# A two-layer conditioned decoder trunk: where the next layer's adaLN modulation is summed inside the mixers

## What was changed

The eight blocks are split into a group of four where all eight stood, a group of two in place of the eight identity products behind the first masks of the RWKV systems, and a group of two in place of the six identity products ahead of the state products. Each group ends in a row tile of its own (`nextr[0..2]`, in banks 6, 3 and 6), which ScalarE copies out. The three row tiles are added and turned in one step: six products with the identity, three accumulated into each half of bank 3, behind the first `u` product; ScalarE then copies `nextmod` out. The counts on the semaphore `next_handed` follow.

```diff
--- before.py
+++ after.py
@@ -202,7 +202,7 @@
         t1, t2, t3 = (pT[:, 3 * i:3 * i + 3, 1:T + 1] for i in range(3))
         lorin = pT[:, 9, 1:T + 1]
         sigx = pT[:, 10, 1:T + 1]
-        modr, nextr = L1[:, 0, :], L1[:, 1, :]
+        modr, nextr = L1[:, 0, :], (L1[:, 1, :], L1[:, 2, :], L1[:, 0, :])
         modsum = scratch[:, PT + 11 * T:PT + 11 * T + 4 * D]
         early = scratch[:, PT + 11 * T:PT + 11 * T + 16 * D].rearrange("p (q n) -> p q n", q=4)
         nextsum = hT.rearrange("p k t -> p (k t)")
@@ -529,7 +529,7 @@
                 return last
 
             act.wait_ge(S["next_handed"], 1)
-            copy(nextr, bank[1][:, 0:T], "next_handed")
+            copy(nextr[0], bank[1][:, 0:T], "next_handed")
             act.wait_ge(S["next_handed"], 3)
             turned_sums(3, 0, 2, nextmod).then_inc(S["next_handed"], 1)
             with act.Fori(0, L) as l:
@@ -602,10 +602,8 @@
                 copy(modr, bank[7][:, 0:T], "mod_handed")
                 act.wait_ge(S["mod_handed"], 3)
                 turned_sums(7, T, 4, modv[:, 16:48]).then_inc(S["mod_handed"], 1)
-                act.wait_ge(S["next_handed"], l * 4 + 5)
-                copy(nextr, bank[6][:, 0:T], "next_handed")
-                act.wait_ge(S["next_handed"], l * 4 + 7)
-                turned_sums(6, T, 2, nextmod).then_inc(S["next_handed"], 1)
+                act.wait_ge(S["next_handed"], l * 8 + 5)
+                copy(nextr[0], bank[6][:, 0:T], "next_handed")
 
                 for n in range(NT):
                     act.wait_ge(S["vret_full"], n + 1)
@@ -621,11 +619,18 @@
                 nc.scalar.activation(sh[:, 6:9, :], pT[:, RG:RG + 3, 1:T + 1], ACT.Tanh, scale=0.5)\
                     .then_inc(S["gate_tanh"], 1)
 
+                act.wait_ge(S["next_handed"], l * 8 + 7)
+                copy(nextr[1], bank[3][:, 0:T], "next_handed")
+                act.wait_ge(S["next_handed"], l * 8 + 9)
+                copy(nextr[2], bank[6][:, 0:T], "next_handed")
                 for n in range(NT):
                     act.wait_ge(S["x_full"], n + 1)
                     copy(xsb, bank[(4, 7)[n]][:, 0:384], "x_copied")
                     act.wait_ge(S["u_full"], n + 1)
                     copy(utok[:, n, :], bank[(5, 4)[n]][:, 0:384], "u_copied")
+                    if n == 0:
+                        act.wait_ge(S["next_handed"], l * 8 + 11)
+                        turned_sums(3, 0, 2, nextmod).then_inc(S["next_handed"], 1)
                 for n in range(NT):
                     act.wait_ge(S["y_full"], n + 1)
                     copy(t2[:, :, n * P:n * P + P], bank[n][:, 0:384].rearrange("p (c t) -> p c t", c=C), "y_copied")
@@ -768,7 +773,7 @@
                 dve.wait_ge(S["round_chain"], l * 3 + 1)
                 v.tensor_scalar(small[:, 8:14], pcol[:, w0:w0 + 6], 0.5, None, ALU.mult)
                 v.tensor_scalar(small[:, 14:17], pcol[:, ka:ka + 3], -1.0, 1.0, ALU.mult, ALU.add)
-                dve.wait_ge(S["next_handed"], l * 4 + 4)
+                dve.wait_ge(S["next_handed"], l * 8 + 4)
                 tell(v.tensor_tensor(modv[:, 0:16], nextmod, pcol[:, b0:b0 + 16], ALU.add), "round_chain")
                 dve.wait_ge(S["round_chain"], l * 3 + 2)
                 tell(gains(0), "round_chain")
@@ -1265,7 +1270,20 @@
 
             sum_rows(nextsum, 2, 1).then_inc(S["next_handed"], 1)
             pe.wait_ge(S["next_handed"], 2)
-            turn_sums(3, 0, nextr).then_inc(S["next_handed"], 1)
+            turn_sums(3, 0, nextr[0]).then_inc(S["next_handed"], 1)
+
+            def next_rows(l, ks, b):
+
+                for k in ks:
+                    w = mix_wait(pe, l, "next", k)
+                    for i in range(2):
+                        for j in range(4):
+                            last = mm(bank[b][ROW_TILE * j:ROW_TILE * j + ROW_TILE, 0:T],
+                                      crow[:, k, ROW_TILE - 1 - i:2 * ROW_TILE - 1 - i],
+                                      w[:, D * i + T * j:D * i + T * j + T], k == ks[0] and i == 0, True,
+                                      skip_group_check=True)
+                    last.then_inc(mix_used, 1)
+                mm(bank[b][:, T:T + P], K("ident"), K("ident")).then_inc(S["next_handed"], 1)
 
             def turn_rows():
 
@@ -1336,19 +1354,7 @@
                     last.then_inc(S["rot_full"], 1)
                 pe.wait_ge(S["mod_handed"], 2)
                 turn_sums(7, T, modr).then_inc(S["mod_handed"], 1)
-                for k in range(8):
-                    w = mix_wait(pe, l, "next", k)
-                    for i in range(2):
-                        for j in range(4):
-                            last = mm(bank[6][ROW_TILE * j:ROW_TILE * j + ROW_TILE, 0:T],
-                                      crow[:, k, ROW_TILE - 1 - i:2 * ROW_TILE - 1 - i],
-                                      w[:, D * i + T * j:D * i + T * j + T], k == 0 and i == 0, True,
-                                      skip_group_check=True)
-                    last.then_inc(mix_used, 1)
-                mm(bank[6][:, T:T + P], K("ident"), K("ident")).then_inc(S["next_handed"], 1)
-                pe.wait_ge(S["next_handed"], l * 4 + 6)
-                pe.sem_inc(S["sync_steps"], 1)
-                turn_sums(6, T, nextr).then_inc(S["next_handed"], 1)
+                next_rows(l, range(0, 4), 6)
                 pe.wait_ge(S["rotated"], 1)
                 pe.wait_ge(S["bonus_ready"], 1)
                 pe.wait_ge(S["btok_copied"], 2)
@@ -1370,7 +1376,7 @@
                         last = turn(bank[4 + n][:, c * P:c * P + P], pTv[:, RV + c, n * P:n * P + P])
                     last.then_inc(S["vret_full"], 1)
                 pe.wait_ge(S["bonus_ready"], 1)
-                pe.wait_ge(S["next_handed"], l * 4 + 8)
+                pe.wait_ge(S["next_handed"], l * 8 + 6)
                 pe.sem_inc(S["sync_steps"], 1)
                 for c in range(C):
                     last = turn(bank[6][:, c * P:c * P + P], pTv[:, RK + c, 0:P])
@@ -1434,7 +1440,9 @@
                         last.then_inc(S["t_full"], 1)
 
                 pe.wait_ge(S["mab_kept"], 4)
-                keep_busy(0, 8)
+                next_rows(l, range(4, 6), 3)
+                pe.wait_ge(S["next_handed"], l * 8 + 8)
+                pe.sem_inc(S["sync_steps"], 1)
                 with pe.Fori(0, 5) as lv:
                     level(lv, False)
                 level(5, True)
@@ -1446,7 +1454,7 @@
                             pe.wait_ge(S["m_kept"], g + 1)
                         inner(lhs, rhs, 0, 0, g, b + g).then_inc(S["m_full"], 1)
                 pe.wait_ge(S["m_kept"], 8)
-                keep_busy(4, 6)
+                next_rows(l, range(6, 8), 6)
                 pe.wait_ge(S["m_kept"], 12)
 
                 for n in range(NT):
@@ -1467,6 +1475,14 @@
                         last = mm(bank[(5, 4)[n]][:, 64 * h:64 * h + 64], sysTT[:, 3 * (2 * n + h % 2) + h // 2, :],
                                   xsb[:, 64 * h:64 * h + 64])
                     last.then_inc(S["u_full"], 1)
+                    if n == 0:
+                        pe.wait_ge(S["next_handed"], l * 8 + 10)
+                        pe.sem_inc(S["sync_steps"], 1)
+                        for j in range(2):
+                            for r in range(3):
+                                last = mm(bank[3][:, P * j:P * j + P], nextr[r][:, j * P:j * P + P], K("ident"),
+                                          r == 0, r == 2)
+                        last.then_inc(S["next_handed"], 1)
                     pe.wait_ge(S["u_copied"], n + 1)
                     if n == 0:
                         for c in range(C):
```

## The computation

```python
D_MODEL, SEQ, DEPTH = 1024, 256, 2        # batch 1
def reference(x, c, ...):
    mod = jnp.einsum('bd,ldm->lbm', jax.nn.silu(c), w_ada) + b_ada[:, None, :]
    for l in range(DEPTH):
        shift1, scale1, gate1, shift2, scale2, gate2 = jnp.split(mod[l][:, None, :], 6, axis=-1)
        h = rms_norm(x, norm1_g[l]) * (1.0 + scale1) + shift1
        p = h @ w_in[l]
        y_rwkv = rwkv7_mixer(p[..., :RWKV_COLS], ...)      # a recurrence over tokens, 6 heads of 64
        y_ret = retention_mixer(p[..., RWKV_COLS:RWKV_COLS + RET_COLS])   # rotary, chunks of 128
        y_pool = pool_mixer(p[..., RWKV_COLS + RET_COLS:], ...)
        mixed = jnp.concatenate([y_rwkv, y_ret, y_pool], -1) @ w_out[l]
        x = x + gate1 * mixed
        h = rms_norm(x, norm2_g[l]) * (1.0 + scale2) + shift2
        x = x + gate2 * moe_ffn(h, ...)                    # 64 experts, top 8, one shared expert
    return rms_norm(x, final_g)
```

## Where the time went without the edit

| | |
|---|---|
| time, median of 3 runs | 1753.55 us (1751.4 to 1755.18) |
| the profiled execution's own time | 1749.04 us |
| its span in the profile | 1747.2 us |
| granted TensorE clock over the span | 0.98 |
| TensorE busy | 1649.4 us (94%) |
| VectorE, ScalarE, GpSimd busy | 575.0, 377.8, 19.5 us |
| chain that ended last, by engine | PE 86%, DMA 5%, ACT 3%, DVE 3% |
| mean DMA rate over the span | 302 GB/s |

### Its profile

How to read it: one execution, slowest core, us unless ns; L and a number is a source line. 1 busy time by engine, 2 the same in 40 slices (tenths; PEclk the granted TensorE clock), 3 DMA queues, 4 the chain that set the end, 5 groups by cost and what they waited for, 6 DMA issues and landing times.

```text
span 1747.2 us, 29136 instructions
## 1 busy us (share of the span) xinstructions
PE 1649.4 (94%) x11884; PEld 1208.6 (69%) x11884; DVE 575.0 (33%) x1109; ACT 377.8 (22%) x711; POOL 19.5 (1%) x26
## 2 busy tenths in 40 slices
PE   4998999999999999999989989999999999999998
PEld 3786988766666666666558869887666666666665
DVE  6583866111111111111135838652111111111113
ACT  2032012222222222222121310031222222222222
POOL 0002000000000000000000020000000000000000
PEclk7999999999999999999999999999999999999998
DMA  9987001899999999994768880018999999999952
GB/s 386 379 289 256 1 1 59 351 417 416 417 405 392 399 394 397 393 400 197 265 242 323 289 283 2 1 49 328 417 416 417 412 386 398 390 404 395 399 227 97
DMA packets 128484, 528.17 MB, mean 302 GB/s; under 512 B 11350, under 2 KB 51228, under 8 KB 86812
## 3 DMA queue, kind: packets, MB, share of 16 engines
q1 hardware_dynamic: 124240, 525.47, 76.6%
q10 hardware_dynamic: 4172, 1.68, 0.4%
HBM read 526.07 MB, written 1.05 MB: 302 GB/s over the span
## 4 chain that ended last, share of the span: by engine, by line
PE 86%; DMA 5%; ACT 3%; DVE 3%; issue 1%; ACTq 1%; SPq 0%; PEld 0%; DVEq 0%; PEldq 0%
PE bank L1212 85%; ACT scratch L497 3%; DMA ring<-in_w_in 2%; DMA con<-in_consts 2%; PE bank L1215 1%; DVE scratch L939 1%; DMA ring<-in_w_ada 1%; DMA ring<-in_we_up 1%; ACTq L540 0%; ACT hT L520 0%; DVE scratch L960 0%; DVE scratch L957 0%; DVE scratch L958 0%; ACTq L482 0%; DVE rstd L1195 0%
## 5 line engine op out<-in xcount | busy, mean ns | idle before, releaser
L1212 PE MATMUL bank<-scratch 128*64 128x256 f32 (+6 forms) x4104 | 517.0, 376 | 13.5 <-ACT scratch L497 5.9
L1212 PEld LDWEIGHTS bank<-scratch 128*64 128x64 f32 (+2 forms) x4104 | 340.5, 158 | 175.7 <-issue 79.9
L1212 PE MATMUL bank<-ring,scratch 128*64 128x256 f32 (+1 forms) x2800 | 380.3, 427 | 4.4 <-DMA ring<-in_we_up 2.8
L497 ACT COPY scratch<-bank 128x512 f32<-128x512 f32 (+3 forms) x289 | 160.1, 561 | 947.5 <-PE bank L1212 923.8
L1212 PEld LDWEIGHTS bank<-ring,scratch 128*64 128x64 f32 x2800 | 199.6, 138 | 165.2 <-issue 83.0
L1212 PE MATMUL bank<-hT,ring 128*128 128x256 f32 x1184 | 265.7, 384 | 18.9 <-ACT hT L520 11.3
L1212 PEld LDWEIGHTS bank<-hT,ring 128*128 128x128 f32 x1184 | 225.7, 192 | 53.6 <-issue 11.8
L1128 DVE SCALAR_TENSOR_TENSOR y_lower<-bank,scratch,y_upper 128x512 fp32r<-128x512 f32 x128 | 96.1, 751 | 358.7 <-ACT y_upper L677 358.7
L677 ACT ACTIVATE y_upper<-bank,scratch 128x512 fp32r<-128x512 f32 x128 | 87.9, 687 | 268.1 <-PE bank L1212 268.1
L1118 DVE TENSOR_REDUCE scratch<-bank 64x1 f32<-64x2 f32 x64 | 9.7, 151 | 404.5 <-PE bank L1212 404.5
L1212 PE MATMUL bank<-onehots_turned,y_upper 128*128 128x256 f32 x512 | 126.1, 284 | 3.1 <-DVE y_lower L1128 3.1
(11 more groups left out here) (209 smaller groups left out, 936.7 us busy)
## 6 DMA issues: line engine op xcount, KB each, us to landing
ring<-in_we_gate SPq DMA_DIRECT2D x70, 1024.0 KB, 8.3
ring<-in_we_up SPq DMA_DIRECT2D x70, 1024.0 KB, 12.3
ring<-in_we_down SPq DMA_DIRECT2D x70, 1024.0 KB, 9.7
scratch<-in_we_gate SPq DMA_DIRECT2D x64, 1024.0 KB, 8.8
scratch<-in_we_up SPq DMA_DIRECT2D x64, 1024.0 KB, 12.9
scratch<-in_we_down SPq DMA_DIRECT2D x64, 1024.0 KB, 10.3
ring<-in_w_ada SPq DMA_DIRECT2D x48, 1024.0 KB, 9.5
ring<-in_w_in SPq DMA_DIRECT2D x24, 1024.0 KB, 8.9
```

The costliest lines, as they stand in the source:

```text
L497: nc.scalar.copy(out_, in_).then_inc(S[told], 1)
L1212: return nc.tensor.matmul(out_, lhsT, rhs, start=start, stop=stop, **kw)
```

## Timing with the edit

The kernel now needs 0.62% less time.

The changed kernel takes 1740.53 us (median of 9 runs, 1738.39 to 1745.01); the kernel before took 1753.55 us in 9 runs beside it (1743.65 to 1756.76). The ratio is 0.9938, 95% interval 0.9921 to 0.9956: 10.9 us less by the ratio, 7.7 to 13.9 by its interval (the two medians themselves lie 13.0 us apart). The profiled spans are 1736.6 us and, before, 1747.2 us.

What follows compares the result with a forecast made beforehand. The scores were taken to wait behind TensorE's eight blocks, and with four blocks for VectorE. Per layer 7.05 us gained less 1.3 us given back, 2 x (7.05 - 1.3) = 11.5 us, gave 1742.0 us, range 1737 to 1747.

Steps and rivals of the forecast that it cites:

- the gain: Start of the scores: with four blocks ahead, VectorE's addition sets it, at about 1028.8 and not 1035.86, 7.05 us earlier per layer.
- What is given back: Later places of the mixer where blocks and turning now stand: 1.3 us per layer lost again.
- 0.2 us at the second: Ahead of the state products: two blocks and an identity product, about 2.1 us, replace 1.60 us and a 0.25 us wait.
- The last term: Adding and turning the rows: six products cost 1.60 us, less 0.57 us of idle time they fill, 1.0 us.
- The first term: Behind the first masks: 3.1 us become 3.2 us (blocks 1.8, identity product 0.80, ScalarE's copy 0.56), 0.1 us.
- The clock: Six levels, 53.7 us per layer: a clock fall costs 21 us in two layers, ending at 1763 us; chance of slower 0.04.

## Afterwards

### Why the prediction was right, and where its steps were off

The prediction said 1742.0 us, in a range of 1737 to 1747; 1740.5 us was measured.

**Main cause.** The scores of the retention part stood behind eight blocks of the next layer's modulation, of which the last two were held by their weight loads, although what the scores need was ready before those two began. In the second layer of the kernel before:

```profile
1029.55 1.07 PE L1212 MATMUL bank<-ring,crow 128*32 128x256 f32 x16 [2.04 <-DMA ring<-in_w_ada]
...
1032.10 1.89 PE L1212 MATMUL bank<-ring,crow 128*32 128x256 f32 x16 [1.48 <-DMA ring<-in_w_ada]
```

With four blocks in that place the scores start 9.87 us after the rotary products in place of 16.95 us, and what holds them is VectorE's rotation: TensorE idles 2.53 us, and starts 0.06 us after VectorE's last addition. The prediction put the gain at 7.05 us per layer; it was 7.04 and 7.13 us. That it is VectorE, and not the amount of TensorE's work ahead of the scores, was shown both ways: with six blocks in that place the scores start at the same 9.88 us, and with the last four blocks left out of the kernel they do too. With all eight in that place and only the turning of the sums moved away, they start at 15.86 and 16.16 us, so some 1 us of the 7 is the turning and 6 us is the last blocks and their loads.

TensorE's 2.5 us of idle time is thus room for two more blocks (0.8 us of it are left then). On what sets VectorE's pace, the trace of the changed kernel shows the product of two rotary tiles with the cosines at 0.68 us once and at 1.75 us in the next round, where it runs beside GpSimd's pooling sums:

```profile
1015.14 0.68 DVE L913 TENSOR_TENSOR scratch<-scratch,con 128x512 f32<-128x512 f32 x1
...
1017.84 1.28 POOL L460 TENSOR_TENSOR scratch<-scratch 128x512 f32<-128x512 f32 x1
1017.91 1.75 DVE L913 TENSOR_TENSOR scratch<-scratch,con 128x512 f32<-128x512 f32 x1
```

The Trainium skill (SBUF — State Buffer, "SBUF: two separate sides") says that a VectorE instruction with two operands in SBUF and a GpSimd instruction that reads SBUF lock each other out of a shared pair of ports. The trace agrees with that in the lengths above; no run here took the pooling away.

**What is given back.** The prediction put this at 1.3 us per layer: 0.1 us at the first pair, 0.2 us at the second, 1.0 us for adding and turning the rows. In the second layer, where both kernels run these places at full clock, the starts in the timelines give 0.12, 0.23 and 0.66 us (3.04 to 3.16, 3.98 to 4.21 and 2.12 to 2.78 us), 1.01 us in sum. These are the rows for the last term, before and then changed:

```profile
1112.64 1.55 PE L1212 MATMUL bank<-scratch 128*128 128x64 f32 x12 [0.57 <-ACT scratch L497]
1114.76 8.13 PE L1212 MATMUL bank<-scratch 128*128 128x128 f32 x54 [0.57 <-ACT scratch L497]
...
1101.33 1.55 PE L1217 MATMUL bank<-scratch 128*128 128x64 f32 x12 [0.57 <-ACT scratch L497]
1102.71 1.56 PE L1217 MATMUL bank<-con,scratch 128*128 128x128 f32 x12
1104.11 3.02 PE L1217 MATMUL bank<-scratch 128*128 128x128 f32 x36
```

The last term was mis-sized: the six products are 1.56 us, near the 1.60 of the forecast, but they start before the product ahead of them has ended, and the next ones before they have, so the step from the `u` product to the state products grew from 2.12 to 2.78 us only. The first term came out right by luck: its identity product was priced at 0.80 us, from a row of the kernel before at half clock, and takes 0.49 us here, and the wait behind it was forecast as 0.56 us for ScalarE's copy and is 0.81 us for VectorE.

**The clock, the step that was missed.** The prediction named the clock as the way to a slower kernel, with a fall through the six doubling levels of the RWKV systems, 21 us in all. That didn't happen: from 1045 to 1097 the granted clock is 1.00. But it took the clock of the stretches around them as unchanged, and it was not: after the scores the mixer took 95.00 and 97.65 us, where 94.87 and 95.03 before plus 1.01 us would be 95.9 and 96.0. The clock falls to 0.50 at two places above all, and stays there for 3 to 10 us at a time.

The first place is the pause ahead of the scores. The kernel before has a fall there in both layers, behind its waits for loads, and the changed kernel in the second layer only: nine transposes behind the scores take 2.18 us there and 1.20 us in the first layer. These are the transposes of the first and of the second layer, then the changed kernel's windows over those few us of the second layer, granted clock 0.72 (the third figure from the end), over a later fall, 0.59, and over the levels behind:

```profile
153.85 1.20 PE L1220 MATMUL bank<-con,scratch 128*128 128x128 f32 x9
...
1025.50 2.18 PE L1220 MATMUL bank<-con,scratch 128*128 128x128 f32 x9
...
1023.00:1029.00 6.00, 5.18 (x39) 4.55 (x39) 3.10 (x7) 0.96 (x2) 0.00 (x0) 0.72 1.06 374
...
1034.00:1038.00 4.00, 4.00 (x20) 3.17 (x21) 1.18 (x3) 1.90 (x2) 0.00 (x0) 0.59 0.00 0
...
1045.00:1097.00 52.00, 50.63 (x474) 49.78 (x474) 41.43 (x83) 0.00 (x0) 0.00 (x0) 1.00 0.08 26
```

In the profiles at hand, kernels whose TensorE stands still for 2 us or more in all ahead of the scores had a fall there in 8 of 10 layers, and in a ninth some 9 us later; kernels with that pause shortened to 0.8 us by two more blocks, or filled with identity products, had none in 6 layers. The later fall shown above, behind a wait of 1.46 us for ScalarE that all these kernels have, came in 5 of the 6 layers in which the scores start at 9.9 us behind a pause of 2 us or more, the ninth layer's among them, and in no other. In the second layer of the changed kernel it costs as much clock, 1.7 us, as the fall ahead of it.

The second place is the state products, and the outputs behind them, some 97 us behind the start of the rotary products. The kernel before had a fall there too, in both layers, with no turning in that place, and so had the kernel with the last four blocks left out. With the turning moved there and the six wide identity products kept, it is gone at that point in all 6 layers profiled (three kernels); one of the six has a shorter fall 10 us earlier, at the first `u` product and the turning (1.70 us of clock lost in place of 3.41). In the changed kernel, where two narrow blocks (products with a 32-wide stationary operand) stand in place of those six, it is there in both layers, and again in both with the pause ahead of the scores filled. Moving the pair of blocks of a kernel with groups of six and two from behind the first masks to this place, and nothing else, brought it back in both layers (from the scores to the output projection 94.5 us in both, in place of 91.2 and 92.9), and putting the identity products back behind the pair in the changed kernel took it away again. So the change pays for having taken out identity products that look like waste, 3.3 us by that swap in the layer where the other kernel had no fall at all; with the turning in its new place, they keep the clock up. Added behind the narrow pair they are not free: they take 1.3 us a layer themselves. And it goes by the place: the narrow pair in place of the other, eight identity products, ahead of the levels, let no fall come there (1.00 from 1045 to 1097). With groups of six and two the kernel took 1730.6 us, ratio 0.9895 (0.9862 to 0.9929), against the 0.9938 of the change (0.9921 to 0.9956); its profile has 0.00 and 1.70 us of clock lost in place of 3.41 and 6.84.

The Trainium skill (TensorE: Matmul & The Clock Gate, "HAM oscillation — how this bites in real kernels") says that waits for loads between short groups of products make the clock fall, so that the next group starts slow. By that, the kernel before should run slow behind its two waits for `w_ada`; the trace agrees, with a granted clock of 0.50 from 155 to 160 and the last block at 1.93 us in place of 1.07, first layer:

```profile
152.45 1.07 PE L1212 MATMUL bank<-ring,crow 128*32 128x256 f32 x16 [1.82 <-DMA ring<-in_w_ada]
155.11 1.93 PE L1212 MATMUL bank<-ring,crow 128*32 128x256 f32 x16 [1.58 <-DMA ring<-in_w_ada]
```

The fall in the state products and outputs is not of that kind: no load is waited for there, and the longest idle time of TensorE is 0.57 us.

So the total came out right partly by luck, because errors cancel: against the work alone, what follows the scores is 0.9 us shorter in the first layer, where it loses 3.41 us of clock in place of some 4.9, and 1.6 us longer in the second, where it loses 6.84 us in place of some 5.0 (the rest of what the kernel before loses lies ahead of the start of the scores); the given-back work was put 0.3 us per layer too high; and the stretch between the two mixers grew by 1.2 us. What stays open: why the fall ahead of the scores comes in one layer and not in the other of the same profile; what in the narrow products fails to hold the clock, their width or their shorter busy time, as no run varied one of these alone, nor moved the stretch without changing the products; how often each fall comes, as the clock is read from one execution of each kernel; and why the stretch between the two mixers, which the change doesn't touch, is 1.2 us longer in the profile after.

### To carry to other kernels

Before moving work out of a run, look for what the next step truly needs and when that was ready: the gain is bounded by that wait, and work up to it is free, so move no more than has to go (two blocks here, not four). Products of the identity that fill waits can be part of the kernel's speed, as the six ahead of the state products were here and the eight ahead of the levels, in these profiles, were not. Useful narrow products in their place look like a saving in the sum of lengths, so compare the granted clock behind them, and not their place alone. Compare stretches between fixed points of the two timelines with the clock beside them, as one fall of 7 us at half speed took some 3 us here, of the 11 us that the whole change is worth.

### What the hardware showed that was not expected

- With the turning behind the first `u` product, six identity products of 128x128, 1.6 us of work, decide over a fall of the clock that comes some 14 us later: with them the 30 records of the second outputs take 3.11 us, and without them 4.77 us, although two blocks of 1.93 us stand in their place.
- Executions of one kernel differ along with the clock. The nine of the changed kernel have spans of 1736.6 us at a mean granted clock of 0.984 (two) and 1743.2 us at 0.978 (one), with those at 0.981 and 0.982 between, from 1738.2 to 1740.2 us.
